# The down product of two layers, with its two row halves as separate matmuls

### What is the reference?

```python
def swiglu(x, w_in, w_out):
    h = x @ w_in
    return (jax.nn.silu(h[..., :D_FF]) * h[..., D_FF:]) @ w_out   # D_FF = 2816

for layer in range(DEPTH):                                        # DEPTH = 2
    ...
    x = layer_norm(ALPHA * x + mix, ln_mix_g[layer], ln_mix_b[layer])
    x = layer_norm(ALPHA * x + swiglu(x, ffn_w_in[layer], ffn_w_out[layer]),
                   ln_ffn_g[layer], ln_ffn_b[layer])
```

### Which lines change?

In the down product of the first two layers, units 4 to 21 are multiplied as pairs of matmuls of 64 rows each. The matmul on rows 0 to 63 adds to bank 2t + h as before, that on rows 64 to 127 to bank 4 + 2t + h. Units 0 to 3 stay whole, as banks 4 to 7 are still in use by transposes until then, and TensorE waits at unit 4 for the last of these to be read. At the boundary VectorE adds banks 4 + 2t + h to x after banks 2t + h.

```diff
+WHOLE = 4
...
+            def halved_unit(v, hi, lo, first, last, tiles):
+
+                pe.wait_ge(w_low, v.n + 1)
+                for t in tiles:
+                    tok = slice(P * t, P * (t + 1))
+                    for h in range(2):
+                        wh, wl = w_hi[:, v.slot, CH * h:CH * (h + 1)], w_lo[:, v.slot, CH * h:CH * (h + 1)]
+                        for i, (left, right) in enumerate(((hi, wh), (hi, wl), (lo, wh))):
+                            for half in range(2):
+                                r = slice(P // 2 * half, P // 2 * (half + 1))
+                                mm = nc.tensor.matmul(ps[:, 4 * half + 2 * t + h, :], left[r, tok], right[r, :],
+                                                      start=(half == 1 and first and i == 0), stop=(last and i == 2))
+                return mm
...
-                joint = KF - KD
+                joint, halved = KF - KD, is_ln[2 * l + 1]
...
-                    rows_unit(Unit(U_D[l] + k), h_hi[:, k, :], h_lo[:, k, :], k == 0, False, (0, 1)).then_inc(w_used, 1)
+                    if halved and k >= WHOLE:
+                        if k == WHOLE:
+                            pe.wait_ge(h_low.sem, h_low.at(l, NC - 1))
+                        mm = halved_unit(Unit(U_D[l] + k), h_hi[:, k, :], h_lo[:, k, :], k == WHOLE, False, (0, 1))
+                    else:
+                        mm = rows_unit(Unit(U_D[l] + k), h_hi[:, k, :], h_lo[:, k, :], k == 0, False, (0, 1))
+                    mm.then_inc(w_used, 1)
...
-                        mm = rows_unit(Unit(U_D[l] + k), h_hi[:, k, :], h_lo[:, k, :], False, k == KF - 1, (t,))
+                        unit = halved_unit if halved else rows_unit
+                        mm = unit(Unit(U_D[l] + k), h_hi[:, k, :], h_lo[:, k, :], False, k == KF - 1, (t,))
...
                     for h in range(2):
                         xh = x[:, t, CH * h:CH * (h + 1)]
                         ins = V.scalar_tensor_tensor(xh, xh, ALPHA, acc[:, 2 * t + h, :], ALU.mult, ALU.add)
+                        if ffn or h == 0:
+                            chain.step(ins)
+                    for h in range(2 if ffn else 0):
+                        chain.settle()
+                        xh = x[:, t, CH * h:CH * (h + 1)]
+                        ins = V.tensor_tensor(xh, xh, tb[:, 2 * t + h, :], ALU.add)
                         if h == 0:
                             chain.step(ins)
                     ins.then_inc(acc_read.sem, 1)
```

### Where does the old version spend its time?

One profiled execution on the slowest core, in us unless ns is written; L12 is line 12 of the kernel. 1 busy time (PEld: TensorE's weight loads), 2 busy tenths in 40 slices (PEclk: granted clock), 3 DMA queues, 4 the chain that ended last, 5 costly groups with the idle time before them and its releaser, 6 DMA issues.

```text
span 1215.1 us, 16830 instructions
## 1 busy us (share of the span) xinstructions
PE 1188.7 (98%) x5800; PEld 976.2 (80%) x5800; DVE 761.8 (63%) x1053; ACT 602.1 (50%) x919; POOL 44.3 (4%) x78
## 2 busy tenths in 40 slices
PE   8999999999988999999999999999999999999997
PEld 6877888888876888888778788888887878888886
DVE  4787554555996855554777676555465777755541
ACT  5555444425664543442555655445356565644430
POOL 0200000000001000000100110000010011000000
PEclk9999999999999999999999999999999999999999
DMA  7677755734812776563465158656626523866540
GB/s 249 196 231 232 254 178 195 228 108 148 276 40 75 221 242 205 173 231 117 139 209 172 50 160 261 207 172 217 199 80 208 179 72 121 262 189 198 167 154 35
DMA packets 160941, 214.07 MB, mean 176 GB/s; under 512 B 12993, under 2 KB 104809, under 8 KB 160880
## 3 DMA queue, kind: packets, MB, share of 16 engines
q1 hardware_dynamic: 155840, 201.52, 51.8%
q10 hardware_dynamic: 4752, 11.53, 2.8%
q0 software_dynamic: 288, 0.23, 0.1%
HBM read 212.17 MB, written 1.06 MB: 175 GB/s over the span
## 4 chain that ended last, share of the span: by engine, by line
PE 83%; DVE 10%; ACT 3%; POOL 2%; issue 2%; DMA 1%; SPq 0%; POOLq 0%; DVEq 0%; ACTq 0%
PE ps L558 25%; PE ps L560 25%; PE ps L559 25%; DVE w_lo L1458 2%; DVE o_acc L1643 2%; PE ps L1014 2%; PE ps L891 1%; POOL stat L1978 1%; PE ps L707 1%; POOL stat L1980 1%; PE ps L715 1%; DVE x L1511 1%; DVE x L1495 1%; DVE stat L1504 1%; DMA raw<-od_w_out 1%
## 5 line engine op out<-in xcount | busy, mean ns | idle before, releaser
L1458 DVE TENSOR_TENSOR w_lo<-raw,w_hi 128x1024 fp32r<-128x1024 f32 x377 | 446.3, 1222 | 128.1 <-ACT w_hi L1080 124.3
L1080 ACT ACTIVATE w_hi<-raw 128x1024 fp32r<-128x1024 f32 x377 | 381.2, 1054 | 137.6 <-PE ps L560 72.2
L558 PE MATMUL ps<-w_hi,a_hi 128*128 128x512 f32 x1040 | 414.0, 398 | 2.6 <-DVE a_lo L1476 1.2
L560 PE MATMUL ps<-w_hi,a_lo 128*128 128x512 f32 x1040 | 406.5, 391 | 0.0
L559 PE MATMUL ps<-w_lo,a_hi 128*128 128x512 f32 x1040 | 405.7, 390 | 0.0
L558 PEld LDWEIGHTS ps<-w_hi,a_hi 128*128 128x128 f32 x1040 | 195.6, 188 | 45.3 <-DVE a_lo L1476 3.3
L560 PEld LDWEIGHTS ps<-w_hi,a_lo 128*128 128x128 f32 x1040 | 195.5, 188 | 41.9
L559 PEld LDWEIGHTS ps<-w_lo,a_hi 128*128 128x128 f32 x1040 | 195.8, 188 | 38.1
L558 PE MATMUL ps<-w_hi,h_hi 128*128 128x512 f32 x480 | 188.7, 393 | 2.4 <-DVE h_lo L1703 1.2
L560 PE MATMUL ps<-w_hi,h_lo 128*128 128x512 f32 x480 | 187.1, 390 | 0.0
L559 PE MATMUL ps<-w_lo,h_hi 128*128 128x512 f32 x480 | 186.9, 389 | 0.0
(11 more groups left out here) (212 smaller groups left out, 749.7 us busy)
## 6 DMA issues: line engine op xcount, KB each, us to landing
raw<-ffn_w_in SPq DMA_DIRECT2D x176, 256.0 KB, 4.1
raw<-w_in SPq DMA_DIRECT2D x96, 256.0 KB, 3.3
raw<-ffn_w_out SPq DMA_DIRECT2D x88, 256.0 KB, 4.0
raw<-w_gate SPq DMA_DIRECT2D x88, 256.0 KB, 3.7
raw<-w_up SPq DMA_DIRECT2D x88, 256.0 KB, 4.5
raw<-w_down SPq DMA_DIRECT2D x88, 256.0 KB, 4.0
raw<-od_w_in SPq DMA_DIRECT2D x40, 256.0 KB, 2.9
raw<-ev_w_in SPq DMA_DIRECT2D x32, 256.0 KB, 4.8
```

The lines of the kernel that those rows point to most:

```text
L558: nc.tensor.matmul(ps[:, bank, :], hi, wh, start=first, stop=False)
L560: return nc.tensor.matmul(ps[:, bank, :], lo, wh, start=False, stop=last)
L1080: nc.scalar.activation(w_hi[:, v.slot, :], raw[:, v.raw, :], ACT.Copy).then_inc(w_high, 1)
L1458: V.tensor_tensor(w_lo[:, v.slot, :], raw[:, v.raw, :], w_hi[:, v.slot, :].bitcast(F32), ALU.subtract).then_inc(w_low, 1)
```

### How long did it take before?

| | |
|---|---|
| time, median of 3 runs | 1219.63 us (1217.61 to 1220.97) |
| profiled execution: its time, its span | 1216.87 us, 1215.1 us |
| TensorE busy | 1188.7 us, 98% of the span |
| VectorE busy | 761.8 us, 63% |
| ScalarE busy | 602.1 us, 50% |
| granted TensorE clock, mean | 0.999 of full speed |
| DMA, mean | 176 GB/s |
| share of the chain that ended last: TensorE, VectorE | 83%, 10% |

### What was predicted before the run?

The prediction took TensorE to bound the kernel wherever the change acts. Boundary additions losing about 1 us in the first layer and 3 in the second, with pairs at par, gave 4 us slower: 1223.5 us, range 1216.5 to 1237.

### Faster or slower?

New time over old: 1.0053, so slower.

The changed kernel takes 1225.78 us, median of 6 runs (1224.86 to 1227.65); the kernel before, run beside it, 1219.06 us (1217.17 to 1221.17). The ratio is 1.0053, 95% interval 1.0038 to 1.0068: 6.7 us slower.

The account below looks back on a forecast made before the run.

Parts of the forecast that it names:

- Additions, predicted 4 us: Layer boundaries: two more VectorE additions per token tile lose about 1 us in the first layer, about 3 in the second.
- 1.5 us a token tile: Layer boundary: two extra VectorE additions of 512 columns, about 0.65 us each, plus small waits, for each token tile.
- let the whole addition count: Second layer's boundary: both tiles' additions stand in the chain TensorE already waits 2.10 us for; about 3 us lost.
- Pairs at par: Down product, 432 pairs: each costs 0.222 to 0.232 us against 0.227, between 2 us won and 2 us lost.
- took half-row and full-row matmuls as equal: Trace before: 16 64-row matmuls of 128 columns take 1.16 us, as eight full-row ones do, so a pair costs one.
- pairs hide the 14 ns: Down product, strongest way to the other side: gives back 6 us, ending at about 1217.5 us; no separate chance given.
- a serialising of the two banks' writes: Down product: if two banks can't take results at full rate, pairs partly serialise, costing up to 98 us; no separate chance.

### Why was the prediction right, and what it lacked?

The measured time is 1225.78 us against 1219.06 before, 6.7 us slower; 1223.5 us was forecast, within 1216.5 to 1237.

*The main cause.* The additions that VectorE makes at the layer boundaries, to join the two banks, stand in the path: about 4 of the 6.7 us. A version with whole matmuls and as many extra VectorE operations took 1224.01 us beside 1218.10 before, and TensorE had the same waits as in the changed kernel (0.94 us in the first layer, 3.51 before the second layer's second tile); its path between fixed marks was 4.05 us longer than before. A version with the pairs and without the additions took 1220.45, with a path 1.08 us longer.

*Additions, predicted 4 us.* This held. The reckoning was 1.5 us a token tile, of which the first layer hides all but 1 and the second layer nothing. Measured: a tile's chain grows by 1.44 us, the first layer loses 1.17 and the second 2.88 us, 4.05 together with whole matmuls. The reason for the difference between the layers was in the profile of before. In the first layer x was ready 0.4 us early for the first tile and 1.76 us for the second. In the second layer TensorE already waited 2.10 us for the second tile. For the first tile of the second layer the prediction gave no row when it let the whole addition count; it was right because that tile's input was ready only 0.16 us early (579.00 against 579.16).

*Pairs at par, predicted between 2 us won and 2 us lost.* The cadence was right: a pair of halves starts every 0.227 us, as a full-row matmul did. The Trainium skill, TensorEngine Tiling (Array Packing), Key Properties, says that different tiles of the array can load and multiply in parallel; the trace agrees, two half-row matmuls in 0.227 us. But two halves in the time of one whole matmul are the same work in the same time. What the reckoning lacked is the cost of entering and leaving the form: the first two steps took 0.31 and 0.34 us instead of 0.227, and the transposes between pairs took 1.02 us to the next pair (269.78 to 270.80) where they took 0.79 (267.55 to 268.34) between full-row matmuls. The pairs alone lengthen the path by 1.08 us. The same section says that changing the tiling mode drains TensorE; the longer steps fit that, though no run here measured the drain by itself.

A sign of the cost stood in the profile of before. The prediction took half-row and full-row matmuls as equal since 16 halves and eight whole ones of 128 columns in the third layer both show a duration of 1.16 us, from starts at 616.65 and 668.45. Their neighbours in TensorE's timeline:

```profile
616.34 0.39 PE L560 MATMUL ps<-w_hi,a_lo 128*128 128x512 f32 x1
...
617.75 0.50 PE L558 MATMUL ps<-w_hi,a_hi 128*128 128x512 f32 x1
...
669.44 0.39 PE L919 MATMUL ps<-g_v,g_far 128*128 128x128 f32 x2
```

To the next matmul's start the eight pairs took 1.10 us and the eight whole ones 0.99. So parity held for the long run of 512-column pairs, but these rows show it less well than the prediction took them to.

*The step that was missing: the clock.* The sum knew only waits and durations. TensorE's clock fell to 1.2 GHz after two waits, and matmuls started 0.43 us apart instead of 0.227 until it was back: 2.4 us in the changed kernel's trace. With unread matmuls in those waits the changed kernel took 1222.88 us, within 1 us of the forecast of 1223.5. That nearness is in part luck: the forecast added 4 us to a median of before of 1219.63 us, which lies above every run of before on record at full clock (1216.30 to 1219.13), and the difference at full clock is over 5 us. The kernel before loses to the same falls in part of its runs (1217.02 us when its waits are filled, 1219.40 beside it when not), so what the clock adds to the difference is only about 1 us: 6.7 less the 5.2 to 5.9 us that remain at full clock on both sides. The forecast was low by 2.3 us for this and for the cost of entering the pairs. The Trainium skill, TensorE: Matmul & The Clock Gate, Part 1, gives the clock two levels, 1.2 and 2.4 GHz, and says that the window in which the chip judges TensorE's activity runs freely and does not restart with a kernel. The traces agree with the two levels (0.43 and 0.227 us between starts). That a wait of 3.23 us was followed by a fall in one trace and by none in another fits the second point, which no run here tests.

*What could have gone the other way.* That pairs hide the 14 ns by which 0.227 us exceeds 512 columns at 2.4 GHz did not happen (a pair still took 0.227 us), and neither did a serialising of the two banks' writes, which would have made it longer.

### What carries over to other kernels?

Splitting a contraction that already fills all 128 rows gave TensorE no more work per microsecond here (0.227 us for a pair as for a whole matmul), and it left two partial sums that VectorE had to join. In such a case, price the joining where it stands in the chain, not by the busy share of the engine that does it. Read the slack from the boundary's own rows (x ready against the transposes' start): here 0.4 us of slack hid about 0.4 of 1.44 us, and the wait that was already there passed the addition on in full (2.10 us became 3.52). And when the kernel before spreads over several microseconds from run to run, look at the granted clock of each run before giving the whole difference to the path.

### What did the runs show of the hardware that was not expected?

TensorE was busy 98% of the span, and still its clock fell to 1.2 GHz after single waits of 2.11 to 3.52 us, in some executions and not in others: the kernel before took 1216.43 to 1219.13 us with a mean clock of 0.998 or 0.999, and 1220.61 to 1222.35 us with 0.995, on one chip. On another chip, filling two waits with 22 unread matmuls narrowed it from 1216.30 to 1221.38 us to 1216.76 to 1218.28 us and made it faster (ratio 0.9987, 0.9977 to 0.9996). Two half-row matmuls of 512 fp32r columns into two banks ran at once at the full rate: 0.227 us for both.
